# A key stage's last token tile in an order of its own, and attention inputs by DMA on two queues

## The edit

The last token tile of the key side gets an order of its own on every engine. Its `u` group moves behind the matmuls of the gate sums, the chain of additions goes ahead of the tile's latent key on VectorE, and the latent key's transposes come last. At the start of attention the rows of ones of the first three buffers come by DMA from a scratch copy, in place of three VectorE operations that the loads of the sums waited for. The first head's ones and sums are asked for on ScalarE's queue, beside the keys and queries on SyncE's. The mask rows of the latent heads come by DMA, together with the load of `w_glu`, at head 4 (`GLU_AT`), in place of one load and three ScalarE copies at the start. The load of `par` goes one head earlier, and two fills on GpSimd go behind the masks.

```diff
+                sp.dma_start(a["rows"][:, :], a["key_rows"][0:2, :]).then_inc(rows_stored, 16)
...
+                    if t == NT - 1:
+                        break
+                    store_inputs(t)
...
+                t, tok = NT - 1, slice((NT - 2) * P, NT * P)
+                sp.wait_ge(f_ready, t + 1)
+                store_pair("fk", fk_out, 2, tok, f_stored)
+                sp.wait_ge(mv_ready, t + 1)
+                store_values(t, mv_out, "mv", mv_stored)
+                store_inputs(t)
+                sp.wait_ge(n_ready, t + 1)
+                store_pair("mn", mn_out, 2, tok, n_stored)
+                sp.wait_ge(p_ready, t + 1)
+                store_pair("mp", mp_out, 4, tok, p_stored)
                 sp.wait_ge(cum_copied, 1)
...
-                for t in range(NT):
-                    pe.wait_ge(x_split, t + 1)
-
-                    group(t, "l", l_ps, (ckv_split, t), l_done)
-                    group(t, "k", k_ps, (k_out, t), k_done)
-                    if t:
-                        turn_fox(t - 1)
-                    group(t, "v", v_ps, (v_out, t), v_done)
...
+                for t in range(NT - 1):
+                    pe.wait_ge(x_split, t + 1)
+                    group(t, "l", l_ps, (ckv_split, t), l_done)
+                    group(t, "k", k_ps, (k_out, t), k_done)
+                    if t:
+                        turn_fox(t - 1)
+                    group(t, "v", v_ps, (v_out, t), v_done)
+                    turn_ckv(t)
+                    if t:
+                        turn_mla(t - 1)
+                    group(t, "u", u_ps, (u_copied, t), u_done)
+                    up(t)
+
+                t = NT - 1
+                pe.wait_ge(x_split, t + 1)
+                group(t, "l", l_ps, (ckv_split, t), l_done)
+                group(t, "k", k_ps, (k_out, t), k_done)
+                turn_ckv(t)
+                turn_fox(t - 1)
+                group(t, "v", v_ps, (v_out, t), v_done)
+                turn_mla(t - 1)
+                up(t)
                 pe.wait_ge(logs, 5)
                 nc.tensor.matmul(l_ps[:, 0:NT * H], tri[:, :], lf[:, 0, :], start=True, stop=True)
                 nc.tensor.matmul(l_ps[:, NT * H:2 * NT * H], ones[:, :], lf[:, 0, :], start=True, stop=True).then_inc(summed, 1)
-                turn_fox(NT - 1)
-                turn_mla(NT - 1)
+                turn_fox(t)
+                group(t, "u", u_ps, (u_copied, t), u_done)
+                turn_mla(t)
                 pe.wait_ge(cum_ready, 1)
...
                 t = NT - 1
-                act.wait_ge(m_sums, NT)
-                nc.scalar.activation(st_m[:, 2, :], st_m[:, 1, :], ACT.Sqrt).then_inc(m_roots, 1)
-                values_out(t)
-                for part in (fox, nope, pe_):
-                    keys_out(t, part)
+                low_rank_out(t)
+                act.wait_ge(logs, 1)
+                nc.scalar.activation(lf[:, 2, :], lf[:, 1, :], ACT.Exp, scale=-1.0).then_inc(logs, 1)
+                mla_roots(t - 1)
+                act.wait_ge(logs, 3)
+                nc.scalar.activation(lf[:, 3, :], lf[:, 2, :], ACT.Ln).then_inc(logs, 1)
+                fox_out(t)
+                fox_values_out(t)
+                kv_out(t)
+                keys_out(t, fox)
+                mla_roots(t)
+                inputs_out(t)
+                keys_out(t, nope)
+                keys_out(t, pe_)
...
-                for t in range(NT):
-                    if t + 1 < NT:
-                        norm_x(t + 1)
+                for t in range(NT - 1):
+                    norm_x(t + 1)
                     low_rank(t)
-                    if t == NT - 1:
-                        log_gates()
...
-                mla_key(NT - 1)
+                t = NT - 1
+                low_rank(t)
+                gate_sizes()
+                mla_key(t - 1)
+                gate_exponentials()
+                split_ckv(t)
+                fox_key(t)
+                log_gates()
                 running_sums()
+                mla_key(t)
                 dve.wait_ge(cum_turned, 1)
                 v.tensor_copy(cumT.rearrange("p n c -> p (n c)"), k_ps[:, 0:2 * P]).then_inc(cum_copied, 1)
...
-    loads = [4 if x else 3 for x, h in heads]
+    loads = [(6 if i < KB else 4) if x else 3 for i, (x, h) in enumerate(heads)]
+    GLU_AT = 4 * PB
...
-        key_rows = waves_[:, :, :].rearrange("p g c -> p (g c)")[:, 0:S]
...
-        MASKS_SET = 6 + 4
-        SS_SET = MASKS_SET + 2
+        MASKS_SET = 4 + 4
+        SS_SET = MASKS_SET + 4
+
+        def load_forget(eng, i):
+
+            h, b = heads[i][1], i % KB
+            k, q = k_in_sb[b], q_in_sb[b]
+            if i < KB:
+                for r in (HD, HD + 2):
+                    eng.dma_start(k[r:r + 1, :].bitcast(F32), a["rows"][0:1, :]).then_inc(k_in[b], 16)
+            r = slice(HD + 1, HD + 2)
+            eng.dma_start(k[r, :].rearrange("o (t s) -> o t s", s=P).bitcast(F32),
+                          a["cum"][1][:, h:h + 1, :].rearrange("t h s -> h t s")).then_inc(k_in[b], 16)
+            r = slice(HD + 2, HD + 3)
+            own_sums = a["cum"][0][:, h:h + 1, :].rearrange("(j e) h s -> h j e s", e=4)[:, :, 3, CHUNK:]
+            eng.dma_start(q[r, :].rearrange("o (j s) -> o j s", s=CHUNK).bitcast(F32), own_sums).then_inc(k_in[b], 16)
...
                     if x:
                         todo = [(k[0:HD, :], a["fk"][h]), (q[0:HD + 2, :], a["q"][0:HD + 2, H + h, :])]
-
-                        r = slice(HD + 1, HD + 2)
-                        todo.append((k[r, :].rearrange("o (t s) -> o t s", s=P), a["cum"][1][:, h:h + 1, :].rearrange("t h s -> h t s")))
-                        r = slice(HD + 2, HD + 3)
-                        own_sums = a["cum"][0][:, h:h + 1, :].rearrange("(j e) h s -> h j e s", e=4)[:, :, 3, CHUNK:]
-                        todo.append((q[r, :].rearrange("o (j s) -> o j s", s=CHUNK), own_sums))
                     else:
                         todo = [(k[0:NOPE, :], a["mn"][h]), (k[NOPE:MQ, :], a["mp"][h]),
                                 (q[0:full[0], :], a["q"][0:full[0], h, :])]
-                    assert len(todo) == loads[i]
-                    for n, (dst, src) in enumerate(todo):
-                        if i < KB and n == 2:
-                            sp.wait_ge(ones_set, i + 1)
+                    for dst, src in todo:
                         sp.dma_start(dst.bitcast(F32), src).then_inc(k_in[b], 16)
+                    if x and i:
+                        load_forget(sp, i)
                 def store_blocks(i):
@@ -1311,17 +1382,18 @@
                 load_keys(0)
-                sp.dma_start(key_rows[MQ:P, :], a["key_rows"]).then_inc(rows_in, 16)
                 load_values(0)
+                sp.dma_start(par[:, :], a["par"]).then_inc(par_in, 16)
                 load_keys(1)
-                sp.dma_start(par[:, :], a["par"]).then_inc(par_in, 16)
                 load_keys(2)
                 load_values(1)
-
-                sp.dma_start(keep["w_glu"][:, :, :], a["s5_w_glu"]).then_inc(keep["glu_in"], 16)
-                sp.dma_start(keep["b_glu"][:, :], a["s5_b_glu"]).then_inc(keep["glu_in"], 16)
                 for n in range(PB, NB_):
                     i, b = divmod(n, PB)
+                    if n == GLU_AT:
+                        sp.dma_start(keep["w_glu"][:, :, :], a["s5_w_glu"]).then_inc(keep["glu_in"], 16)
+                        sp.dma_start(keep["b_glu"][:, :], a["s5_b_glu"]).then_inc(keep["glu_in"], 16)
+                        for r in range(KB):
+                            sp.dma_start(k_in_sb[r][MQ:MQ + 2, :].bitcast(F32), a["rows"][:, :]).then_inc(rows_in, 16)
                     if b == 0 and i + 2 < NH:
                         load_keys(i + 2)
                     if b == LAG and i % 2 == 0 and i + 2 < NH:
@@ -1341,9 +1413,7 @@
                 cs.do(pool.memset(ident_b[:, :], 0.0))
                 cs.do(pool.memset(mask[:, :, :], 0.0))
                 cs.do(pool.memset(maskT[:, :], 0.0))
-                cs.do(pool.memset(chunk_max[:, :, :, :], MASKED))
-                cs.do(pool.memset(k_out[:, STEP:, :, :], 0.0))
-                cs.then(pool.memset(z[:, 0:1], 0.0))
+                cs.then(pool.memset(chunk_max[:, :, :, :], MASKED))
                 cs.then(pool.affine_select(out=ident_b[:, :], in_=ident_b[:, :], compare_op=ALU.not_equal, fill=1.0,
                                            base=0, pattern=[[-1, P]], channel_multiplier=1))
@@ -1353,6 +1423,8 @@
                                                base=0, pattern=[[-1, CHUNK]], channel_multiplier=1))
                 cs.then(pool.affine_select(out=maskT[CHUNK:P, :], in_=maskT[CHUNK:P, :], compare_op=ALU.is_ge, fill=MASKED,
                                            base=0, pattern=[[1, CHUNK]], channel_multiplier=-1))
+                cs.do(pool.memset(k_out[:, STEP:, :, :], 0.0))
+                cs.do(pool.memset(z[:, 0:1], 0.0))
                 pool.wait_ge(k_in[0], arrived[0])
```

(111 more changed lines are left out.)

## The program it belongs to

```python
log_f = jax.nn.log_sigmoid(ff + b_f)           # forgetting attention, 8 heads of 64
cum = jnp.cumsum(log_f, axis=1)
k = rmsnorm(fk.reshape(B, S, 8, 64), k_norm);  v = fv
kv = rmsnorm(ckv, kv_a_norm) @ w_kv_up         # latent attention, 8 heads of 64 + 32
k = rmsnorm(concat(k_nope, rope(kpe)), k_norm)
logits = q @ k.T * scale                       # blocks of 128 queries
logits += cum[query] - cum[key]                # forgetting heads alone
y = softmax(where(allowed, logits, -inf)) @ v
# third branch: a diagonal state-space layer on the inputs u; then gates, merge, out projection, residual
```

## The kernel as it stood

| | us |
|---|---|
| median of 3 runs | 1011.63 |
| lowest, highest | 1008.27, 1013.02 |
| the profiled execution | 1018.34 |
| its span on the slowest core, core 4 | 1016.6 |
| spans of the 8 cores | 1012.8, 998.4, 986.6, 998.4, 1016.6, 1003.7, 1012.2, 1004.0 |
| their granted clock | 0.895, 0.902, 0.914, 0.906, 0.886, 0.893, 0.895, 0.896 |

### One profiled run, no edit

How to read it: one execution, slowest core, us unless ns; L and a number is a source line. 1 busy time by engine, 2 the same in 40 slices (tenths; PEclk the granted TensorE clock), 3 DMA queues, 4 the chain that set the end, 5 groups by cost and what they waited for, 6 DMA issues and landing times. The chain is left out here.

```text
span 1016.6 us, 12588 instructions; the slowest of 8 cores (986.6 to 1016.6 us)
## 1 busy us (share of the span) xinstructions
PE 892.8 (88%) x4506; PEld 736.1 (72%) x4506; DVE 526.5 (52%) x1192; ACT 417.9 (41%) x707; POOL 277.9 (27%) x274
## 2 busy tenths in 40 slices
PE   3789998469999999999999579889888889897998
PEld 3667787347888888888888448778677668686786
DVE  2569654283333444333343442856756865851691
ACT  3564644363334433333434332443343444352440
POOL 2201490310001100000110046475475484520000
PEclk9777887679999999999999855899899999899788
DMA  6945568363144232423422292424344453314931
GB/s 160 290 135 206 181 190 248 126 202 109 67 143 135 74 125 105 146 85 129 131 74 84 100 254 75 87 56 108 82 96 115 87 120 89 66 22 162 340 139 42
DMA packets 64581, 131.76 MB, mean 130 GB/s; under 512 B 5848, under 2 KB 36312, under 8 KB 61032
## 3 DMA queue, kind: packets, MB, share of 16 engines
q1 hardware_dynamic: 60568, 117.41, 38.3%
q0 software_dynamic: 3952, 13.55, 4.6%
HBM read 96.14 MB, written 34.80 MB: 129 GB/s over the span
## 5 line engine op out<-in xcount | busy, mean ns | idle before, releaser
L818 POOL TENSOR_TENSOR ke_x_rest<-key_xT,ke_x_lead 128x1024 fp32r<-128x1024 f32 x16 | 38.4, 2402 | 299.1 <-ACT ke_x_lead L919 299.1
L1597 ACT ACTIVATE at_probs<-at_st 128x512 f32<-128x512 f32 (+1 forms) x96 | 49.8, 526 | 161.7 <-PE at_st L1466 99.3
L1466 PE MATMUL at_st<-at_q,at_k 67*128 67x64 f32 (+7 forms) x512 | 105.6, 343 | 8.7 <-DVEq L1706 8.5
L113 PE MATMUL ow_blk<-ow_w_rest,ow_x_lead 128*128 128x512 f32 (+1 forms) x176 | 77.5, 440 | 33.0 <-DVE ow_w_rest L507 33.0
L1692 DVE TENSOR_REDUCE at_chunk_max<-at_s 128x1 f32<-128x512 f32 x96 | 64.9, 689 | 79.4 <-PE at_s L1436 53.1
L1483 PE MATMUL at_o<-at_probs,at_v 128*66 128x64 f32 (+3 forms) x512 | 97.2, 328 | 2.4 <-issue 2.4
L1466 PEld LDWEIGHTS at_st<-at_q,at_k 67*128 67x128 f32 (+1 forms) x512 | 84.6, 210 | 16.7 <-DVEq L1706 10.9
L507 DVE SCALAR_TENSOR_TENSOR ow_w_rest<-ow_w_raw,gain,ow_w_lead 128x512 fp32r<-128x512 f32 (+1 forms) x88 | 62.4, 768 | 40.9 <-ACT ow_w_lead L423 40.6
L1483 PEld LDWEIGHTS at_o<-at_probs,at_v 128*66 128x66 f32 x512 | 63.7, 154 | 18.9 <-issue 9.4
L114 PE MATMUL ow_blk<-ow_w_lead,ow_x_lead 128*128 128x512 f32 (+1 forms) x176 | 76.4, 434 | 0.0
L115 PE MATMUL ow_blk<-ow_w_lead,ow_x_rest 128*128 128x512 f32 (+1 forms) x176 | 75.9, 431 | 0.0
(11 more groups left out here) (377 smaller groups left out, 2152.0 us busy)
## 6 DMA issues: line engine op xcount, KB each, us to landing
ow_w_raw<-in_w_own SPq DMA_DIRECT2D x40, 512.0 KB, 5.8
me_w_raw<-in_w_mix SPq DMA_DIRECT2D x10, 1024.0 KB
key_xT<-in_xT SPq DMA_DIRECT2D x16, 512.0 KB, 4.9
ke_x_tok<-in_x SPq DMA_DIRECT2D x16, 512.0 KB
key_w<-in_w_key SPq DMA_DIRECT2D x24, 256.0 KB, 4.2
scratch_fv<-ke_fv_out SPq DMA_DIRECT2D x16, 264.0 KB, 3.3
scratch_mv<-ke_mv_out SPq DMA_DIRECT2D x16, 264.0 KB, 2.2
at_v<-scratch_fv SPq DMA_DIRECT2D x4, 1056.0 KB, 7.6
```

The source lines that it names most:

```text
L113: nc.tensor.matmul(out, v[0](k), w[1](k), start=first and k == 0, stop=False)
L818: pool.tensor_tensor(x_rest[:, t % 2, :, :], xT[:, t % 2, :, :], x_lead[:, t % 2, :, :].bitcast(F32), ALU.subtract).then_inc(x_split, 1)
L1466: ins = nc.tensor.matmul(out, k[0:f, ks].bitcast(F32), q[0:f, qs].bitcast(F32), start=True, stop=not diagonal)
L1597: nc.scalar.activation(probs[:, n % RING, 0:cols], st_ps[n % ST][:, 0:cols], ACT.Exp).then_inc(probs_ready, 1)
```

## A guess before measuring

TensorE was taken to bound the key and attention stages, so only its idle time between them could be won: 4.0 us in the tail plus 1.3 us at the opening, 5.3 us, giving 1005.5 us, range 996 to 1012.

## On the chip

New time over old: 1.0043, so close to no change.

The changed kernel takes 1014.87 us (median of 20 runs), the kernel before 1009.92 us in 20 runs beside it: ratio 1.0043, 95% interval 1.0022 to 1.0064, so some 4 us slower. The medians here are of all runs, the ratios leave out those in which the cores of one die were slowed by a lower granted clock. The profiled execution of the changed kernel took 1010.51 us, with a span of 1008.8 us on its slowest core, core 6.

The account below looks back on a forecast made before the run.

Parts of the forecast that it names:

- The tail: End of the key stage: the reordered running sums let the last stores issue 4.5 us earlier, counted as 4.0 us.
- The last latent keys: In the tail, with the sums put under the input group: they end about 2 us earlier.
- The opening of the first head: Start of attention: two queues and no wait for the rows of ones bring TensorE's start 1.0 to 1.5 us earlier.
- the wait for the rows of ones: Opening of attention: one issue of 1.59 us, against about 0.55, was read as this wait, which the change removes.
- a fixed 3.2 us behind it: Opening of attention: TensorE began 3.2 us after the load of the first head's sums ended its issue.
- Later heads don't wait: Attention after the first head: ones and mask taken off VectorE and ScalarE give nothing more.
- the mask rows that no longer load at the start: Start of attention: the mask taken off VectorE and ScalarE was counted as giving nothing more.
- The route to the other side: Clock after the tail: one more idle wait keeps the slowest core 5 to 10 us longer at 1.2 GHz, 1014 us; slower 0.07.

## Review

### Why the prediction was wrong

The forecast was 5.3 us faster, from 4.0 us in the tail and 1.3 us at the opening. The kernel became 0.43% slower (ratio 1.0043, interval 1.0022 to 1.0064).

**The main cause.** The change asks for `par`, 1344 KB of state-space parameters, ahead of the second head's keys, queries and sums. TensorE needs those loads as soon as the first head's key and query products and its first block of logits are done, while `par` feeds the state-space branch alone, GpSimd first. The packets of the second head's query sums, which it waits for last, end 21.5 us after the first load's issue in place of 15.5, those of its keys at 17.8 in place of 14.2 (mean of 8 cores), and TensorE waits 6.9 us in place of 1.2 ahead of the second head. With that one load put back behind the second head's in the changed kernel, the wait is 0.3 us and the ratio to the kernel before 0.9966 (0.9936 to 0.9995). With that one load moved ahead in the kernel before, and nothing else changed, the wait is 8.8 us and the ratio 1.0069 (1.0043 to 1.0096). The one line, moved in either direction, brings the loss or takes it away, so this is shown.

**The tail: mechanism and size right.** The tail is the end of the key side, from its last token tile on. The forecast was that the running sums under the last input group bring the end of the key side 4.0 us forward. On the mean of cores the stretch from the last tile's first matmul to the first load of attention went from 35.0 to 31.1 us, 3.9 us. The last latent keys were to be ready about 2 us earlier; on the cores shown they were ready 25.7 us after that matmul in place of 27.8. In the time of the whole kernel it is less certain: with the tail's order alone the ratio was 0.9979 (0.9947 to 1.0012).

**The opening of the first head: wrong sign.** The forecast was that a second queue, and no wait for the ones, bring the first matmul 1.0 to 1.5 us forward. It came later: 7.6 us after the first load's issue, before 6.6. Two errors made the term. An issue of 1.59 us, that of the key sums, was taken for the wait for the rows of ones. On core 4 it began at 584.51 us, while the first of the three operations that write the ones, which is all that the first head needs, was done near 584.4 (a third of this row):

```profile
583.05 4.06 DVE L1683 TENSOR_SCALAR at_k<-ident 32x2048 fp32r<-32x2048 f32 x3 [3.48 <-PEq L104]
```

On every core the ones were ready before that issue began, and on core 0 the issue took 0.55 us; the end of the last issue went from 2.6 to 2.0 us after the first one's start on the mean of cores, so 0.6 us was all that could be gained there. And the end of the last issue was taken for what ends the wait, with a fixed 3.2 us behind it. The keys' 64 packets of 8 KB end 4.5 to 4.9 us after the first issue on the mean of cores in every kernel run, so little was to be had from earlier issues of the small loads; and on the second queue the last small packets ended at 6.4 us, before at 4.6. With the ones and sums back on the first queue they ended at 5.7 us and the first matmul came at 6.9 us; the time didn't change measurably (ratio 1.0045 beside 1.0043). So the second queue accounts for most of the 1.0 us. That the rest comes from the two more rows loaded ahead of the sums is likely and wasn't tested alone. The Trainium skill says in "DMA: Bandwidth & Descriptors", section "Issuing engines are not separate DMA queues", that transfers started by several engines run on the same 16 DMA engines and interleave, so that a second issuing engine saves issue time alone. The trace agrees: with the same loads the last issue of the first head ended 2.0 us after the first one's start on two queues and 3.4 us on one (mean of 8 cores), and nothing landed earlier for it.

**The step that failed.** "Later heads don't wait" was true of the kernel before (0.28 us on the core shown, 1.2 us on the mean) and was carried over to a kernel whose diff puts 1344 KB more in front of the second head. A wait near zero says that the loads come just in time, not that there is time to spare: on core 6 of the kernel before it was already 3.4 us and on core 0 5.2 us. In place of nothing the step was worth 5.7 us of waiting. The profile of before had the rows to price it. GpSimd waited 6.9 us for `par` on core 4, and no wait of that size of another engine was put down to GpSimd:

```profile
POOL at_arg L1373 <- DMA at_par<-scratch_par: 6.9, 1, 6.9
```

and `par` landed 13.8 us after its issue:

```profile
at_par<-scratch_par SPq DMA_DIRECT2D x1, 1344.0 KB, 13.8
```

Its packets alone took 8.5 us from the first to the last (mean of 8 cores). An earlier `par` could spare GpSimd a wait that, by these rows, held up no other engine for long, at the price of several microseconds in front of loads that TensorE waits for. The prediction didn't name it.

**A smaller miss.** The prediction also gave nothing to the mask rows that no longer load at the start. With the load of `par` put back, the second head waited 0.3 us in place of 1.2 in the kernel before, and the stretch from head to head was 9.0 us in place of 10.4, as 256 KB of mask rows were gone from ahead of it. Without the move of `par` the rest of the change is thus 0.34% faster than the kernel before (0.9966, interval 0.9936 to 0.9995), some 3.4 us against the forecast 5.3.

**The route to the other side.** The prediction's way to a slower kernel was a longer stretch at 1.2 GHz behind the tail. The granted clock doesn't bear it out. It stood at 0.50 (1.2 GHz) until 18 to 46 us after the first attention matmul before, and until 24 to 47 us in the changed kernel, with the median at 41 and at 25 us. With the tail's new order alone it came back 17 to 32 us after that matmul. In the profiled executions the earlier return hides the net loss of 2.8 us up to the second head: from the last tile's first matmul to the third head it is 71.2 us in both. With the opening's changes alone the kernel was slower by 0.67%, and with the tail's alone not slower.

**Would another queue have helped?** With `par` asked for on ScalarE's queue the wait was still 6.5 us. What delays the second head is how many bytes are under way ahead of it, not which of the two queues they are on. That is also what follows from the section of the Trainium skill named above, "Issuing engines are not separate DMA queues" in "DMA: Bandwidth & Descriptors", by which they interleave on the same 16 DMA engines, and this run agrees.

**Does the wait account for the loss, and what stays open.** Against the kernel with `par` put back the changed one waits 6.6 us longer ahead of the second head, 0.66% of the kernel, and their ratios are 0.77% apart (1.0043 against 0.9966). With `par` moved ahead in the kernel before, the wait is 7.5 us longer, 0.75%, and the ratio 0.69% above 1. Within the intervals the longer wait accounts for the whole loss. Open is whether the 3.9 us of the tail come through in full in the kernel's time, as the interval of the tail alone holds 1. Open is also why the full clock comes back at such different times, 17 to 50 us after the first attention matmul over the cores of all the profiled executions; nothing here isolated it.

### What to carry to other kernels

At the start of a stage, order loads by the time at which the engine that bounds the kernel needs them, and count the bytes ahead of each; a load that moved up by one place delays all behind it, and here it did so on either of two queues. A wait of almost nothing in the trace of before is no slack: ask of every moved load who now stands behind it. When a wait ends with a landing, look at the bulk of the packets too before pricing an earlier issue of the small ones. And before a long issue is called a wait, compare the same issue on the other cores.

### What the runs showed of the hardware

- An issue can be held when a large transfer has just been handed over. With the first values (1056 KB) just asked for, the next issue on SyncE took 3.5 to 4.5 us for `par` in the changed kernel and 3.7 to 4.5 us for the second head's keys with `par` put back; with `par` under way on the other queue the keys' issue took 5.7 to 9.8 us (ranges over 8 cores). `w_glu` (1024 KB), behind the loads of three heads, took 12.22 us on core 4 of the kernel before. Most others took about 0.5 us. The hold alone didn't cost: with `par` put back the needed loads stood behind it and TensorE waited 0.3 us.
- Small packets on a second queue were not served sooner than on the first: the 256-byte packets of the first head's query sums ended at 6.4 us on the second queue, though asked for earlier, and at 5.7 us on the first (mean of 8 cores).
- Per execution the spans of the 8 cores lie 11 to 36 us apart, and a core's stretch at 1.2 GHz behind the handoff lasts 17 to 50 us after the first matmul. A span of one profile said 8 us faster where 20 runs say 4 us slower.
